# A hybrid gMLP and Mamba-2 block on eight cores: one program for all cores becomes two programs by core parity

**Profile.** The page is one execution under the profiler, slowest core; times in us unless marked ns, Lnnn a source line. Parts: engine busy times, 40 slices in busy tenths (PEclk is TensorE's granted clock), DMA queues, the critical chain, the costliest instruction groups (busy, mean ns, idle before and its releaser), DMA issues.

```text
span 3157.9 us, 49486 instructions; the slowest of 8 cores (3116.1 to 3157.9 us)
## 1 busy us (share of the span) xinstructions
PE 3012.0 (95%) x15646; PEld 1432.6 (45%) x15950; DVE 1639.9 (52%) x2590; ACT 1406.1 (45%) x2819; POOL 441.3 (14%) x828
## 2 busy tenths in 40 slices
PE   6999999999999989999999989999999899999997
PEld 2444444444444444444444434444444344444443
DVE  3887885666521346766221556764214556662114
ACT  5577655667411136566220356664111455761011
POOL 2111111111111111111111111111111111111111
PEclk9999999999999999999999999999999888999998
DMA  9988976989999989898999978989999877989996
GB/s 198 194 148 158 176 127 128 168 152 158 161 184 182 179 173 173 163 173 153 175 184 169 190 160 165 179 161 155 188 179 182 169 145 140 168 166 148 159 172 150
DMA packets 157836, 524.96 MB, mean 166 GB/s; under 512 B 17680, under 2 KB 17936, under 8 KB 153488
## 3 DMA queue, kind: packets, MB, share of 16 engines
q0 software_dynamic: 115344, 419.61, 79.2%
q1 hardware_dynamic: 42240, 102.17, 11.1%
HBM read 924.24 MB, written 17.04 MB: 298 GB/s over the span
## 4 chain that ended last, share of the span: by engine, by line
PE 61%; DVE 14%; ACT 9%; issue 8%; DMA 7%; SPq 1%; DVEq 1%; ACTq 0%; POOL 0%; POOLq 0%
PE ps L646 55%; DVE sb_cacc L1155 5%; PE ps L664 3%; DMA sb_ring<-wn 2%; DMA out<-sb_yac 2%; DMA sb_ybuf<-x_all 2%; ACT sb_dec L979 2%; ACT sb_e L969 1%; DVE sb_scT L1234 1%; ACT sb_cacc L878 1%; ACT L969 1%; ACT sb_dec L985 1%; DMA sb_dec<-acd 1%; SPq L506 1%; DVE sb_hT L1043 1%
## 5 line engine op out<-in xcount | busy, mean ns | idle before, releaser
L646 PE MATMUL ps<-sb_hT,sb_ring 128*128 128x512 bf16 x7745 | 1770.9, 383 | 26.5 <-ACT sb_gz L890 8.8
L646 PEld LDWEIGHTS ps<-sb_hT,sb_ring 128*128 128x128 bf16 x7936 | 773.3, 98 | 935.9 <-issue 87.8
L558 POOL DMA_DIRECT2D sb_ring<-wn x800 | 425.0, 533 | 2671.3 <-PE ps L646 2276.8
L1155 DVE SCALAR_TENSOR_TENSOR sb_cacc<-sb_xpre,sb_cols,sb_cacc 128x512 f32<-128x512 f32 x672 | 503.0, 750 | 261.0 <-ACT sb_cacc L878 212.5
L646 PE MATMUL ps<-sb_ybuf,sb_ring 128*128 128x512 bf16 x2010 | 450.3, 379 | 2.0
L1132 DVE TENSOR_TENSOR sb_dec<-sb_dec,ps 128x512 f32<-128x512 f32 x128 | 88.0, 687 | 596.9 <-PE ps L646 596.9
L646 PE MATMUL ps<-sb_vm,sb_ring 128*128 128x512 bf16 x1753 | 393.1, 380 | 2.3
L895 ACT ACTIVATE sb_dec<-ps,sb_cols 128x512 f32<-128x512 f32 x128 | 87.9, 687 | 689.1 <-PE ps L646 689.0
L646 PEld LDWEIGHTS ps<-sb_ybuf,sb_ring 128*128 128x128 bf16 x2048 | 200.1, 98 | 241.9
L646 PEld LDWEIGHTS ps<-sb_vm,sb_ring 128*128 128x128 bf16 x1792 | 174.3, 98 | 205.8 <-issue 2.3
L664 PE MATMUL ps<-sb_ring,sb_hT 128*128 128x512 bf16 x996 | 253.4, 407 | 12.0 <-DMA sb_ring<-wn 8.2
(11 more groups left out here) (189 smaller groups left out, 2254.1 us busy)
## 6 DMA issues: line engine op xcount, KB each, us to landing
sb_ring<-wn POOLq DMA_DIRECT2D x800, 512.0 KB, 8.8
sb_dec<-acd SPq DMA_DIRECT2D x32, 1024.0 KB, 10.1
sb_ybuf<-x_all SPq DMA_DIRECT2D x80, 256.0 KB, 15.5
sb_xt<-x_all SPq DMA_DIRECT2D x24, 256.0 KB, 9.2
out<-sb_e SPq DMA_DIRECT2D x24, 256.0 KB, 5.1
out<-sb_yac SPq DMA_DIRECT2D x24, 256.0 KB, 2.6
sb_gz<-x_all SPq DMA_DIRECT2D x16, 256.0 KB, 9.1
sb_cacc<-x_all SPq DMA_DIRECT2D x12, 256.0 KB, 6.8
```

The source lines that it names most:

```text
L558: e.dma_start(out=ring[:, i % NSLOT, :], in_=wn[block_of(name, n)]).then_inc(*on("w%d" % (i % NSLOT), WEIGHTS[i], by=16))
L646: m = e.matmul(pb(b), lhsT=wv[:, kc, :], rhs=rhs[kc], start=(kc == 0), stop=(kc == 15))
L1155: e.scalar_tensor_tensor(out=cacc[:, m % NCA, :], in0=xpre[:, m % NCV, t:t + 512], scalar=cols[:, C_CW + 32 * t + ci:C_CW + 32 * t + ci + ...
```

**Starting point.**

| what | value |
|---|---|
| time, median of 3 runs | 3143.8 us (3142.32 to 3145.1) |
| profiled execution, span of its slowest core (core 2) | 3157.9 us |
| spans of the 8 cores in it | 3116.1 to 3157.9 us |
| TensorE busy / VectorE / ScalarE | 95% / 52% / 45% of the span |
| DMA engines, mean; HBM read | 166 GB/s; 924 MB, 298 GB/s |
| weight loads | 800 of 512 KB (as written in bfloat16) |

**Computes.**

```python
h = rms_norm(x, norm_w)                                    # x (4, 4096, 2048)
proj = h @ w_in                                            # u, v, z_a | z_b, xBC, dt | gate logits
# branch A: chunks of 128 positions, 8 channel groups
v = layer_norm(v, ln_w, ln_b)
y_a = silu(z_a) * u * (tril(W_s) @ v + b_s)
# branch B: Mamba-2, 32 heads of 64, 8 B/C groups, state 128, chunks of 128
xbc = silu(causal_depthwise_conv(xbc, conv_w, conv_b))     # 4 taps
dt = softplus(dt_raw + dt_bias); a = -exp(a_log)
y_b = ssd_chunked_scan(xs, dt, a, B, C) + d_skip * xs      # the state runs along all 4096 positions
y_b = grouped_rms_norm(y_b * silu(z_b), norm_w_b)
# merge
merged = sigmoid(g0) * (y_a @ w_br[0]) + sigmoid(g1) * (y_b @ w_br[1])
out = rms_norm(x + merged @ w_out, final_norm_w)
```

**Patch.** The kernel's instructions are written twice, once for even and once for odd cores, under a branch on the core's number. `Half(prefix, main)` holds one plan: the even cores have no state passes and four full passes of 4 chunks (512 positions), the odd cores four state passes and four full passes of the same width. The flag is gone, with the two multiplications of halo and H. Passes can be up to 5 chunks wide, so the tiles are 640 columns wide (W), of which 512 are used, and each projection has a loop over segments, here always of one. To make room, the weight ring has 7 slots, the convolution has 3 accumulators (NCA), the three xt tiles, xrs and acT are gone (xrs and the transposed sums use gmx), and the descriptor scratch is 4096 bytes. The residual tiles: 5 are loaded ahead, and tiles 5 to 15 go to the places of the next pass's x tiles, each as soon as the next pass's hT tile has read its x tile there. Output staging has 6 places instead of 4. In the unit list only a few places move: the C halo copy at t + 4.6, the tail of group 7 by 0.1 beats, and the spatial constants at beat 2.6 on even cores.

```diff
-NSLOT = 8
-NXT = 3
-NRS = 8
+W = 640
+NSLOT = 7
+NRS = 5
 NCV = 3
-NCA = 4
+NCA = 3
+FOUT = (0, 1, 2, 3, 4, 5, 0, 1, 2, 3, 4, 5, 2, 3, 4, 5)
...
+HALVES = (Half((), (4, 4, 4, 4)), Half((4, 4, 4, 4), (4, 4, 4, 4)))
...
-    nc = bass.Bass("TRN2", target_bir_lowering=False)
+    nc = bass.Bass("TRN2", target_bir_lowering=False, dynamic_dma_scratch_size=4096)
...
-        fout = [e2[:, 0, :], e2[:, 1, :], yac[:, 0, :], yac[:, 1, :]]
+        fout = [e2[:, 0, :], e2[:, 1, :], yac[:, 0, :], yac[:, 1, :]] + [
+            scT[:, a:a + 2].rearrange("p j t -> p (j t)").bitcast(F32) for a in (0, 2)]
...
-        residual = [xt[:, i, :] for i in range(NXT)] + [gz[:, 0, :], gz[:, 1, :], gmx[:], cbs[:], e2[:, 1, :]]
+        residual = [gz[:, 0, :], gz[:, 1, :], cbs[:], e2[:, 1, :], yac[:, 0, :]]
...
+        def residual_place(h, p, d):
+            place = residual[d] if d < NRS else homes[d] if p == h.last else homes[d - NRS]
+            return place[:, 0:h.n(p)]
...
                 elif u[0] == "xr":
                     _, p, d = u
                     if d == 0:
                         e.wait_ge(*at("ga", p, 15))
+                        e.wait_ge(*at("yo", p, 7, 1))
                     if d < NRS:
-                        e.wait_ge(*at("pj", p, "g0", 8 + d))
+                        e.wait_ge(*at("pj", p, "g0", 8 + d, h.ls(p)))
+                    elif p == h.last:
+                        e.wait_ge(*at("pj", p, "b1", d, h.ls(p)))
                     else:
-                        e.wait_ge(*at("xn", p, d - NRS))
+                        e.wait_ge(*at("hT", p + 1, d - NRS))
...
                 elif u[0] == "br":
...
-                        if p > 4:
+                        if h.early(p):
                             e.wait_ge(*at("mg", p - 1, 15))
-                        else:
-                            e.wait_ge(*at("Kc", 15))
...
                 elif n in CONV:
+                            if h.early(p) and n == "x" and i == 0:
+                                e.wait_ge(*at("xn", p - 1, 10, h.ls(p - 1)))
...
                 elif k == "ee":
...
-                    elif p > 4:
-                        e.wait_ge(*at("out0", p - 1, 12))
-                        e.wait_ge(*at("out1", p - 1, 13))
+                    elif h.early(p):
+                        e.wait_ge(*at("out0", p - 1, 6))
+                        e.wait_ge(*at("out1", p - 1, 7))
...
-                elif k == "fH":
-                    e.wait_ge(*at("Hn", 3, 7, 0))
-                    e.tensor_scalar(out=H[:].rearrange("p g n -> p (g n)"), in0=H[:].rearrange("p g n -> p (g n)"),
-                                    scalar1=cols[:, C_FLAG:C_FLAG + 1], scalar2=None, op0=ALU.mult).then_inc(*on("Hflag"))
...
-                    if d >= 4 and p < 7:
-                        e.wait_ge(*at("out%d" % (d % 4), p, d - 4))
-                    e.scalar_tensor_tensor(out=fo_place(p, d), in0=xnew[:, d, :], scalar=cols[:, C_FW + d:C_FW + d + 1],
-                                           in1=frs[:], op0=ALU.mult, op1=ALU.mult).then_inc(*on("fo", p, d))
+                    if d in (4, 5) and p < h.last:
+                        e.wait_ge(*at("hT", p + 1, d + 6))
+                    if d >= 6 and p < h.last:
+                        e.wait_ge(*at("out%d" % FOUT[d], p, d - (6 if d < 12 else 4)))
+                    e.scalar_tensor_tensor(out=fo_place(h, p, d), in0=xnew[:, d, 0:w], scalar=cols[:, C_FW + d:C_FW + d + 1],
+                                           in1=frs[:, 0:w], op0=ALU.mult, op1=ALU.mult).then_inc(*on("fo", p, d))
...
+        def by_half(e, program):
+            with e.If(e.partition_id() % 2):
+                sg.half = 1
+                program(e, HALVES[1])
+            with e.Else():
+                sg.half = 0
+                program(e, HALVES[0])
```

More of the change, by code:

```diff
@@ L76, in order @@
         return [u for _, _, u in sorted(self.items)]
[L79 to L107, removed]
@@ L219, in make_schedule @@
[L219 to L239, removed]
@@ L242 @@
[L242 to L261, removed]
@@ L325, with __init__, main, early @@
-BANK, BANK_FREE = bank_plan()
+class Half:
+    def __init__(self, prefix, main):
+        self.nc = list(prefix) + list(main)
+        self.np = len(prefix)
+        self.last = len(self.nc) - 1
+        self.start = []
+        b = 0.0
+        for p, c in enumerate(self.nc):
+            if p == self.np and p:
+                b += 1.0
+            self.start.append(b)
+            b += (176.0 if self.main(p) else 24.0) * c / 4
+        self.xcol = [16 * 128 * sum(self.nc[:p]) for p in range(len(self.nc))]
+        self.ocol = [16 * 128 * sum(self.nc[self.np:p]) for p in range(len(self.nc))]
+        self.make_schedule()
+        self.convs = [u[1:4] for u in self.sched if u[0] == "tp"]
+        self.conv_at = {v: i for i, v in enumerate(self.convs)}
+        self.weights = []
+        for u in self.sched:
+            if u[0] == "pj" and u[4] == 0:
+                self.weights.append((u[1], u[2], u[3]))
+            elif u[0] == "vv" and u[3] == 0:
+                self.weights += [(u[1], "v", 4 * u[2] + q) for q in range(4)]
+        self.w_at = {w: i for i, w in enumerate(self.weights)}
+        self.bank_plan()
+    def main(self, p):
+        return p >= self.np
+    def early(self, p):
+        return p > self.np
+    def n(self, p):
+        return 128 * self.nc[p]
+    def segs(self, p):
+        return {4: [(0, 4)], 5: [(0, 3), (3, 2)]}[self.nc[p]]
+    def seg(self, p, s):
+        c0, m = self.segs(p)[s]
+        return 128 * c0, 128 * (c0 + m)
+    def ls(self, p):
+        return len(self.segs(p)) - 1
+    def pairs(self, p):
+        return [(c, min(2, self.nc[p] - c)) for c in range(0, self.nc[p], 2)]
+    def lq(self, p):
+        return len(self.pairs(p)) - 1
+    def back2(self, p, g):
+        return (p, g - 2) if g >= 2 else (p - 1, 6 + g)
+    def back1(self, p, g):
+        return (p, g - 1) if g else (p - 1, 7)
+    def project(self, pl, f, t, p, n, i):
+        for s in range(self.ls(p) + 1):
+            pl.put(t + 0.6 * f * s, "pj", p, n, i, s)
+            pl.put(t + (1.05 if s == self.ls(p) else 0.65) * f, "ev", p, n, i, s)
+    def conv_block(self, pl, f, t, p, n, i, silu):
+        self.project(pl, f, t, p, n, i)
+        pl.put(t + 1.3 * f, "tp", p, n, i)
+        pl.put(silu, "si", p, n, i)
+    def plan_prefix(self, pl, p):
+        b, f = self.start[p], self.nc[p] / 4
+        def at(x):
+            return b + f * x
+        for g in range(8):
+            t = 3 * g
+            for j in range(2):
+                self.conv_block(pl, f, at(t + j), p, "x", 2 * g + j, at(t + j + 2.3))
+            self.conv_block(pl, f, at(t + 2), p, "B", g, at(t + 4.3))
+            for q in range(self.lq(p) + 1):
+                x = t + 5.5 + q * (1.0 if self.nc[p] == 4 else 0.7)
+                pl.put(at(x), "tr", p, g, q)
+                pl.put(at(x + 0.2), "tv", p, g, q)
+            pl.put(at(t + 8.3), "st", p, g, 0)
+            pl.put(at(t + 8.5), "hc", p, g, 0)
+        pl.put(at(0.6), "da", p)
+        pl.put(at(0.8), "dt", p)
+        pl.put(at(2.6), "db", p)
+        pl.put(at(2.8), "dw", p)
+        pl.put(at(4.2), "dx", p)
+        pl.put(at(5.9), "de", p)
+        if p == self.np - 1:
+            pl.put(at(2.0), "hk")
+        self.plan_norm(pl, p + 1, at(0.2), 0.75 * f, at(14.0), 0.55 * f)
+    def plan_norm(self, pl, p, t_sq, step_sq, t_sc, step_sc):
+        for k in range(16):
+            pl.put(t_sq + k * step_sq, "sq", p, k)
+            if self.early(p):
+                pl.put(t_sq + 0.6 + k * step_sq, "na", "x", p, k)
+            if not self.early(p) or k == 15:
+                pl.put(t_sq + 1.2 + k * step_sq, "nx", p, k)
+            pl.put(t_sc + k * step_sc, "sc", p, k)
+        pl.put(t_sq + 1.3 + 15 * step_sq, "rs", p)
+    def plan_main(self, pl, p):
+        b, f, nc, ls = self.start[p], self.nc[p] / 4, self.nc[p], self.ls(p)
+        def at(x):
+            return b + f * x
+        for j in range(4):
+            for c in range(nc):
+                t = at(11 * j + 7) + c
+                pl.put(t, "vv", p, j, c)
+                pl.put(t + 1.05, "v1", p, j, c)
+        pl.put(at(44.2), "nv", p)
+        fill = [11 * g + 3 for g in range(4)] + [11 * g + x for g in range(4, 8) for x in (3, 5, 7, 9, 10)]
+        fill += [88 + x for x in range(8)]
+        for cb in range(16):
+            tz, tu = fill[2 * cb], fill[2 * cb + 1]
+            tm = tu if cb >= 2 else 45.9 + cb
+            self.project(pl, f, at(tz), p, "gz", cb)
+            self.project(pl, f, at(tu) + 0.001, p, "gu", cb)
+            for s in range(ls + 1):
+                pl.put(at(tm + 0.9) + 0.01 * s, "mx", p, cb, s)
+                pl.put(at(tm + 1.1) + 0.01 * s, "mk", p, cb, s)
+        for g in range(8):
+            t = 11 * g
+            self.conv_block(pl, f, at(t + 0), p, "x", 2 * g, at(t + 3.6))
+            self.conv_block(pl, f, at(t + 1), p, "x", 2 * g + 1, at(t + 3.7))
```

(264 more changed lines are left out.)

1021 lines of the change are left out of this document (463 added, 558 removed).

**Outcome.** New time over old: 1.050, so slower.

| what | before | after |
|---|---|---|
| time, median | 3143.4 us (3142.3 to 3145.1) | 3326.2 us (3296.1 to 3374.3) |
| span of the even cores in the profiled execution | 3116.1 to 3157.9 us | 2847.1 to 2862.0 us |
| span of the odd cores in it | 3124.8 to 3141.6 us | 3276.1 to 3294.6 us |
| mean granted clock of a core | 0.978 to 0.990 | 0.968 to 0.972 |

The changed kernel is slower: ratio 1.050, 95% interval 1.0479 to 1.0521.

What follows compares the result with a forecast made beforehand. The prediction took TensorE to bound the kernel, with the slowest core setting the time. Gains of 6 + 4 + 10 us less 7 us of costs gave 13 us, hence 3130 us, range 3098 to 3156.

Steps and rivals of the forecast that it cites:

- seven weight slots at 5 us: In the v stages, which hold four slots each, one weight slot less was estimated to add 5 us.
- later residual loads and the branch at 2 us: Residual tiles 5 to 15 starting after the next pass's hT tiles, and two programs branching once: 2 us lost.
- premise that TensorE bounds the kernel: In the last boundary-free stretch, 2720 to 3158 us, core 3 has TensorE busy 400 of 421.6 us, clock 0.98.
- The forecast's way to slower: Each of 16 v stages meets the longest weight wait, 2.6 us: 42 us more, about 3166 us; slower had chance 0.18.
- 10 us were counted for shorter waits of VectorE on output stores: At pass boundaries, six staging places shorten VectorE's store waits, so TensorE's C-tile and statistics waits give 10 us back.
- The 14.5 and 4.0 us: At a pass boundary, VectorE was said to stand 14.5 and 4.0 us behind output stores holding its four staging places.
- 6 us for fewer cores that can end last: At the kernel's end, even cores drop out as slowest: worth up to 16 us, counted as 6.
- 4 us for the clock: Even cores idle near the end may raise the clock from 0.98 to 1.0 over 438 us: at most 9, counted 4.

Runs made afterwards that it cites:

- the two-plan one: Changed kernel with packed broadcast, vm narrowed to 512 columns and eight weight slots, even cores without state passes: median 3112.9 us, ratio 0.9901 to the kernel before.

**Why the prediction was wrong.**

**The main cause was not in the sum.** The change was forecast to be 13 us faster and took 5.0 per cent longer, because the 640-column layout cut each broadcast of the decay rows (one load that copies four rows from DRAM into all 128 partitions of `dec`, 32 times in a run) from 128 pieces of 8 KB into 512 of 2 KB. It landed in 18.7 us instead of 10.1, and ScalarE, which runs its static list in order, waited 174 us for it instead of 10. With the layout of this broadcast alone put back, the changed kernel took 3169.1 to 3174.7 us (ratio to the kernel before on the same chip 1.009) instead of 3296.1 and 3305.8 (ratio 1.050); with the split alone put into the kernel before, that took 3359.1 to 3365.6 us instead of 3141.9 to 3146.0 (ratio 1.070). The step of the prediction that failed is its list of costs: seven weight slots at 5 us, later residual loads and the branch at 2 us, and nothing for the wider rows, whose extra columns it took as room that is not used. The hardware queue's packets, 42,240 before and 54,528 after with the same 102.17 MB, could have been counted from the access pattern: 32 x 384 more. The forecast's premise that TensorE bounds the kernel held in the last 438 us, on which it was read, and not in the groups: in the first 175 us of a full pass after the change TensorE was idle for 25.

**Where the late data hurts.** ScalarE stands before the exponential of the decay rows; behind it in its list are the v evictions (copies of the v projection out of the banks, the buffers of TensorE's results). They hold the banks, TensorE waits for those (53.5 us in v matmuls, 49.8 us for the gate's eviction), the v weights stay in their slots, and the DMA engines run dry: in one group that was followed on core 3, they moved 72 GB/s from 590 to 595.5 us and 3 GB/s in the 6.5 us behind it. The gates and output projections of the first full pass, which use no such broadcast, kept TensorE busy for 350 of 355 us at a clock of 1.00.

**Why 2 KB pieces land late.** While the broadcast of that group was under way, the engines moved 175 GB/s, as in the full stretches of the kernel, and weight loads were in flight. Nor do the pieces hold the engines for long: the hardware queue's packets took 11.1% of 3157.9 us before and 11.4% of 3294.6 us after, an estimated 0.8 us more for each broadcast (2.5 us with the split alone in the kernel before, where they took 12.8% of 3357.6 us), while the landing came 8.6 and 10.3 us later. That points to a smaller share for the broadcast beside the weight loads. No run took the weight loads away, so this link is argued and not shown. The Trainium skill, page "DMA: Bandwidth & Descriptors", section "Queues, rings and completion order", states that an engine takes turns between queues by packets of some 9 to 17 descriptors. By that rule four times the pieces need about four times the turns against the weight queue, and the trace's direction agrees (18.7 against 10.1 us); the turns themselves are not in the trace. The Trainium skill, same page, section "Specifications", gives 512 bytes as enough for line rate. By this alone 2 KB pieces would cost nothing, and the measured landing decides against using it here.

**Seven slots were under-priced.** 5 us were counted. In the kernel before, one slot less raised the waits for weights at the v matmuls from at most 14.6 us on any core to 10.0 to 30.6 us, and the time by about 12 us. In the changed kernel with the broadcast packed again and its vm tile narrowed, an eighth slot was worth 1.0 per cent (ratios 1.0002 with seven and 0.9901 with eight, on two chips). The forecast's way to slower, 2.6 us in each of 16 v stages or 42 us, met the wait closely (43.3 us after the change) and named a real cost, but not the main one.

**The pass boundary gained, but not in the way forecast.** 10 us were counted for shorter waits of VectorE on output stores, once six staging places replaced four. TensorE's wait for the C tile did fall, from 13.1 to 21.8 us on the eight cores before to 3.0 to 6.1 us on the odd cores after. But VectorE did not wait less for those stores: on core 3 in all 36.0 us before and 42.8 us after, and 36.5 to 38.0 us on the odd cores with the broadcast packed, the eighth slot back and the vm tile narrowed. So six places did not shorten these waits. The 14.5 and 4.0 us that the forecast took for VectorE's waits are lengths of stores on the chain of waits: under the first VectorE was idle for 12.5 us, under the second it worked. VectorE's waits on core 3, before, then after (total, times, longest):

```profile
DVE sb_e L1316 <- DMA out<-sb_e: 26.4, 10, 6.5
DVE sb_yac L1316 <- DMA out<-sb_yac: 9.6, 6, 3.1
```

```profile
DVE sb_e L1450 <- DMA out<-sb_e: 22.9, 6, 7.5
DVE sb_yac L1450 <- DMA out<-sb_yac: 19.9, 9, 3.6
```

With the broadcast packed, the eighth slot back and the vm tile narrowed the kernel took 3113 us, 0.99 of the kernel before. Which of the moved stores, residual loads and tiles gave that was not tried, and the 2 us for residual loads and the branch were not tried by themselves.

**The even cores' early end gave nothing that shows.** 6 us for fewer cores that can end last and 4 us for the clock were counted. The clock of the last 438 us stayed at 0.98 with the even cores gone, and a kernel in which all eight cores had full work (so that the first half of the output was not computed) took 3114.5 us where the two-plan one, on another chip, took 3111.7 to 3120.4. The even core that ended last in the one profile of before was a chance of that execution: in the 13 runs of that kernel that the ratios of the experiments rest on, an odd core ended last in seven, and in only two did the slowest odd core end more than 3.2 us before the last core. In each of these runs one core of every pair ended 12.1 to 16.3 us after the other, in some pairs the even one and in some the odd one.

**What to carry to other kernels.**

When a tile gets wider than the data in it, count the contiguous pieces of every DMA that touches it: the same bytes in four times the pieces can land twice as late beside a busy queue, and the packet count of the profile shows it at once. Then ask which in-order engine waits for that transfer and what else stands in its line. Price a ring slot where several slots are held together, and not by the median landing time of a load. And take an engine's idle time from the waits of that engine: a transfer's length on the chain of waits need not be time that the engine stood.

**What the runs showed of the hardware.**

A wait on TensorE can cost more than its length. In one group of the changed kernel (core 3) TensorE stood for 4.74 us because the broadcast of the decay rows was late. The granted clock fell from 0.94 in the 30 us before the gap to 0.59 in the 6.5 us behind it, in which TensorE was busy throughout, that is, mostly at its lower level of 1.2 GHz (0.5 of the higher one, 2.4 GHz). The first 16 matmuls behind the gap took 6.17 us and the next 16 3.62 us, when the clock was 1.00. The columns are stretch, length, busy us (instructions) of TensorE, its weight loads, VectorE, ScalarE and GpSimd, clock, DMA share, GB/s:

```profile
560.00:590.00 30.00, 25.98 (x156) 12.97 (x155) 17.65 (x25) 9.68 (x18) 2.64 (x5) 0.94 1.03 175
590.00:595.50 5.50, 0.83 (x5) 0.29 (x3) 0.77 (x2) 5.23 (x9) 0.00 (x0) 0.86 0.39 72
595.50:602.00 6.50, 6.43 (x19) 2.49 (x20) 2.82 (x6) 4.73 (x15) 0.00 (x0) 0.59 0.01 3
602.00:610.00 8.00, 8.00 (x39) 3.61 (x38) 2.99 (x6) 6.10 (x13) 2.64 (x5) 1.00 0.34 49
```

Over the whole run the mean clock of a core was 0.968 to 0.972 with the split broadcast and 0.983 to 0.990 with only that put back; with the split alone put into the kernel before it was 0.958 to 0.962, where it had been 0.978 to 0.990.
